# Two attentions: units ordered by heads instead of by query tiles, and two output tiles begun early

### What does this kernel compute?

```python
# first attention (nsa): per head, two of the three branches
o = gates[..., 0, None] * o_cmp + gates[..., 1, None] * o_slc + gates[..., 2, None] * o_win
x = x + from_q_groups(o) @ w_o
...
# second attention (swa)
o = banded_attention(q, k, v, SWA_WINDOW, sinks)
x = x + from_q_groups(o) @ w_o + b_o
...
# after each of them
x = x + conv_ffn(rms_norm_2(x, norm_ffn[i]), ...)
```

### What does the change do?

The units go by heads: for every two pairs of heads, query tiles with long and short key ranges alternate, so that the heads are finished in order. Each attention does the first six of eight slices of output tile 0 ahead of its last unit's turning, the first six of output tile 1 behind the last unit, and then the last two slices of both; the output product's tiles go round four PSUM banks instead of two. In the second attention the last query tile is copied out of PSUM when it is scaled and its rotation is done in steps between units.

```diff
-RING = {"wo_pool": ..., 
+RING = {"nsa_o": [2, 3, 0, 1], "swa_o": [2, 3, 0, 1], "wo_pool": ...,
...
-MERGED = {"nsa_o": 3 * KT, "swa_o": NT * KT + 3 * KT}
...
-NSA_UNITS = [(c, 1 if i >= 2 else 2, m, i) for i in range(NT) for c in range(0, 8, 1 if i >= 2 else 2) for m in range(2)]
-SWA_UNITS = ([(c, 2, 0, i) for i in range(2) for c in range(0, 6, 2)] + [(6, 2, 0, i) for i in range(2)]
-             + [(c, 2, 0, i) for i in range(2, NT) for c in range(0, 8, 2)])
+NSA_UNITS = [(c, 2 if i < 2 else 1, m, i) for n in range(0, KT, 2)
+             for i, c in ((2, n), (3, n), (1, n), (2, n + 1), (3, n + 1), (0, n)) for m in range(2)]
+SWA_UNITS = [(c, 2, 0, i) for c in range(0, KT, 2) for i in (1, 2, 3, 0)]
+
+def merged_at(units, count):
+    at = {}
+    for c, pairs, m, i in units:
+        for r in range(pairs if m == 0 else 0):
+            count += 1
+            at[c + r] = count
+    return at
+
+MERGED = {"nsa_o": merged_at(NSA_UNITS, 0), "swa_o": merged_at(SWA_UNITS, NT * KT)}
+MERGED_LATE = 2
...
# ScalarE, second attention's queries
-                if j == 0:
-                    act.wait_ge(freed, T0["swa"] + 1)
-                    b, bias = TB[:, 0], col("b_v")
+                if j in (0, 9):
+                    act.wait_ge(freed, T0["swa"] + j + 1)
+                    b, bias = TB[:, j // 9], col("b_v") if j == 0 else col("b_q", 7)
...
# VectorE, attention
                 evac(v0)
                 weight(v0)
-                if queries:
-                    queries(2)
                 for v in range(v0, last):
...
+                    if queries and v - v0 in (1, 3, 5, 7):
+                        queries(2 + (v - v0) // 2)
                 output(last - 1)
...
# VectorE, queries(n)
                 if n == 2:
-                    turned(9)
+                    dve.wait_ge(qb_ready, 10)
+                    step.mark(nc.vector.scalar_tensor_tensor(TS, TB[:, 1], -(float(DH) ** -0.5), sn, ALU.mult, ALU.mult))
+                if n == 3:
+                    step.wait()
+                    step.mark(nc.vector.scalar_tensor_tensor(TB[:, 1], TB[:, 1], float(DH) ** -0.5, cs, ALU.mult, ALU.mult))
+                if n == 4:
+                    step.mark(nc.vector.stream_shuffle(TS, TS, swap))
+                if n == 5:
+                    step.wait()
+                    nc.vector.tensor_tensor(QN[:, 7], TB[:, 1], TS, ALU.add).then_inc(q_last, 1)
...
# TensorE
+            def merged_part(stage, j, ks):
+                w, t = W0[stage] + j, T0[stage] + j
+                if ks[0] == 0:
+                    wait_bank(t)
+                    pe.wait_ge(tile_split, w)
+                for k in ks:
+                    if j == 0:
+                        pe.wait_ge(merged, MERGED[stage][k])
+                    mm(psum(BANK[t]), WH[:, w % SPL, k], XH[:, k], start=(k == 0), stop=False)
+                    mm(psum(BANK[t]), WH[:, w % SPL, k], XL[:, k], start=False, stop=False)
+                    ins = mm(psum(BANK[t]), WL[:, w % SPL, k], XH[:, k], start=False, stop=(k == KT - 1))
+                if ks[-1] == KT - 1:
+                    ins.then_inc(tile_used, 1)
...
                 for v in range(v0, last):
                     if v + 2 < last:
                         score(v + 2)
+                    if v + 2 == last:
+                        pe.wait_ge(p_exp, last - 1)
+                        merged_part(stage, 0, range(KT - MERGED_LATE))
                     if v + 1 < last:
                         turn(v + 1)
...
                     output(v)
+                merged_part(stage, 1, range(KT - MERGED_LATE))
+                merged_part(stage, 0, range(KT - MERGED_LATE, KT))
+                merged_part(stage, 1, range(KT - MERGED_LATE, KT))
...
-            linear("nsa_o")
+            linear("nsa_o", first=2)
...
-            linear("swa_o")
+            linear("swa_o", first=2)
```

More of the change, by code:

```diff
@@ L74, in stored @@
     return IN_ORDER[w] if w < len(IN_ORDER) else w
-RING = {"wo_pool": [0, 1, 0, 1, 0, 1, 2, 3], "in": [0, 1, 2, 3, 4, 5, 6], "gu0": [0, 1, 2, 3, 4, 5], "gu1": [0, 1, 2, 3, 4, 5], "swa": [4, 5, 2, 3, 0, 1, 4, 6, 0, 1]}
+RING = {"nsa_o": [2, 3, 0, 1], "swa_o": [2, 3, 0, 1], "wo_pool": [0, 1, 0, 1, 0, 1, 2, 3], "in": [0, 1, 2, 3, 4, 5, 6], "gu0": [0, 1, 2, 3, 4, 5], "gu1": [0, 1, 2, 3, 4, 5], "swa": [4, 5, 2, 3, 0, 1, 4, 6, 0, 1]}
 BANK, HELD, _last = [], [], {}
@@ L337, in build @@
         qb_raw, qb_ready, q_scaled = sem("qb_raw"), sem("qb_ready"), sem("q_scaled")
+        q_last = sem("q_last")
         ff_conv, ff_silu, mid_ready, down_mm = sem("ff_conv"), sem("ff_silu"), sem("mid_ready"), sem("down_mm")
@@ L1498, in scaled @@
                 b = product("swa", j)
-                if j == 0:
-                    nc.vector.tensor_tensor(TB[:, 0], psum(b), rstd[:], ALU.mult).then_inc(freed, 1)
+                if j in (0, 9):
+                    dve.wait_ge(freed, t0 + j)
+                    nc.vector.tensor_tensor(TB[:, j // 9], psum(b), rstd[:], ALU.mult).then_inc(freed, 1)
                 else:
@@ L1592, in channel_major @@
                 for k in range(KT):
-                    if j == 0 and stage in MERGED:
-                        pe.wait_ge(merged, MERGED[stage] + k + 1)
-                    elif j == 0:
+                    if j == 0:
                         pe.wait_ge(xh_ready, X0[stage] + k + 1)
@@ L1630, in second_tile, with linear @@
                 ins.then_inc(tile_used, 1)
-            def linear(stage, n=KT, q=None):
-                for j in range(n):
+            def merged_part(stage, j, ks):
[4 more added lines that the diff above has]
+                for k in ks:
+                    if j == 0:
+                        pe.wait_ge(merged, MERGED[stage][k])
[4 more added lines that the diff above has]
+                    ins.then_inc(tile_used, 1)
+            def linear(stage, n=KT, q=None, first=0):
+                for j in range(first, n):
                     if stage == "in" and j < 2:
@@ L1900, in last_chunk, with attention @@
                 pe.wait_ge(freed, T0["nsa_o"])
-            def attention(units, v0, swa, lead=None, last_tile=None):
+            def attention(stage, units, v0, swa, lead=None, last_tile=None):
                 def score(v):
@@ L1911, in score @@
                     if swa:
-                        pe.wait_ge(freed, T0["swa"] + 2 + c + pairs)
+                        pe.wait_ge(*((q_last, 1) if c == 6 else (freed, T0["swa"] + 2 + c + pairs)))
                     if swa and v == v0 + 1:
@@ L2007, in _ @@
             pe.wait_ge(cs_arg, NT)
-            attention(NSA_UNITS, 0, False, last_chunk)
+            attention("nsa_o", NSA_UNITS, 0, False, last_chunk)
             pe.wait_ge(o_done, len(NSA_UNITS))
-            linear("nsa_o")
+            linear("nsa_o", first=2)
             ffn(0, 3)
@@ L2013, in _ @@
             linear("swa", 9, 4)
-            attention(SWA_UNITS, len(NSA_UNITS), True, None, lambda: channel_major("swa", 9, 10))
+            attention("swa_o", SWA_UNITS, len(NSA_UNITS), True, None, lambda: channel_major("swa", 9, 10))
             pe.wait_ge(o_done, len(NSA_UNITS) + len(SWA_UNITS))
-            linear("swa_o")
+            linear("swa_o", first=2)
             ffn(1, 5)
```

### Where does the old version spend its time?

How to read it: one execution, slowest core, us unless ns; L and a number is a source line. 1 busy time by engine, 2 the same in 40 slices (tenths; PEclk the granted TensorE clock), 3 DMA queues, 4 the chain that set the end, 5 groups by cost and what they waited for, 6 DMA issues and landing times.

```text
span 1654.8 us, 20967 instructions
## 1 busy us (share of the span) xinstructions
PE 1617.8 (98%) x8074; PEld 1271.4 (77%) x8074; DVE 988.4 (60%) x1363; ACT 626.8 (38%) x1225; POOL 640.9 (39%) x417
## 2 busy tenths in 40 slices
PE   8999999999999999999999999999899999999998
PEld 6888667677888666688888888888558888888886
DVE  7987255567835677637555564457853655556444
ACT  4222334434723666533222232334553322222323
POOL 3444311054422332244444444444334544444442
PEclk9999999999999999999999999999999999999998
DMA  7222201042211000023222223223002223233221
GB/s 256 101 90 102 77 20 45 14 186 95 95 65 64 14 2 2 2 76 102 89 102 100 92 102 104 101 88 103 27 1 89 96 96 102 90 102 97 94 102 51
DMA packets 37812, 133.81 MB, mean 81 GB/s; under 512 B 4753, under 2 KB 5201, under 8 KB 37201
## 3 DMA queue, kind: packets, MB, share of 16 engines
q1 hardware_dynamic: 35840, 125.71, 22.2%
q10 hardware_dynamic: 1872, 6.75, 1.1%
HBM read 130.35 MB, written 2.10 MB: 80 GB/s over the span
## 4 chain that ended last, share of the span: by engine, by line
PE 87%; issue 4%; DVE 4%; ACT 2%; POOL 1%; DMA 1%; ACTq 0%; DVEq 0%; POOLq 0%
PE ps L1599 18%; PE ps L1600 18%; PE ps L1601 18%; PE ps L2000 5%; PE ps L2001 5%; PE ps L2002 4%; PE ps L1920 3%; PE ps L1954 3%; PE ps L1935 3%; ACT sb_arena L730 1%; PE ps L1656 1%; PE ps L1686 1%; PE ps L1924 1%; PE ps L1708 1%; POOL sb_w_lo L432 1%
## 5 line engine op out<-in xcount | busy, mean ns | idle before, releaser
L432 POOL TENSOR_TENSOR sb_w_lo<-sb_raw,sb_w_hi 128x1024 fp32r<-128x1024 f32 x226 | 554.8, 2455 | 814.5 <-ACT sb_w_hi L460 789.0
L1599 PE MATMUL ps<-sb_x_hi,sb_w_hi 128*128 128x512 f32 x1368 | 536.5, 392 | 2.2 <-DVE sb_arena L1396 1.8
L1601 PE MATMUL ps<-sb_x_hi,sb_w_lo 128*128 128x512 f32 x1368 | 532.5, 389 | 0.0
L1600 PE MATMUL ps<-sb_x_lo,sb_w_hi 128*128 128x512 f32 x1368 | 532.3, 389 | 0.0
L460 ACT CAST sb_w_hi<-sb_raw 128x1024 fp32r<-128x1024 f32 x226 | 237.8, 1052 | 651.7 <-PE ps L1601 479.0
L1599 PEld LDWEIGHTS ps<-sb_x_hi,sb_w_hi 128*128 128x128 f32 x1368 | 256.8, 188 | 59.2 <-issue 2.9
L1600 PEld LDWEIGHTS ps<-sb_x_lo,sb_w_hi 128*128 128x128 f32 x1368 | 256.9, 188 | 53.7 <-issue 1.2
L1601 PEld LDWEIGHTS ps<-sb_x_hi,sb_w_lo 128*128 128x128 f32 x1368 | 256.8, 188 | 53.6
L1436 DVE TENSOR_TENSOR sb_x_lo<-sb_arena,sb_x_hi 128x512 fp32r<-128x512 f32 x44 | 98.3, 2240 | 104.5 <-ACT sb_x_hi L788 104.5
L2002 PE MATMUL ps<-sb_x_hi,sb_w_lo 128*128 128x512 f32 x336 | 130.7, 389 | 0.0
L2000 PE MATMUL ps<-sb_x_hi,sb_w_hi 128*128 128x512 f32 x336 | 130.7, 389 | 0.0
(11 more groups left out here) (284 smaller groups left out, 1864.6 us busy)
## 6 DMA issues: line engine op xcount, KB each, us to landing
sb_raw<-in_w SPq DMA_DIRECT2D x227, 512.0 KB, 3.2
sb_arena<-in_cmp_w1k ACTq DMA_DIRECT2D x1, 2048.0 KB, 9.5
sb_arena<-in_cmp_w1v ACTq DMA_DIRECT2D x1, 2048.0 KB, 15.4
out<-sb_resid SPq DMA_DIRECT2D x8, 256.0 KB, 2.3
sb_resid<-in_x SPq DMA_DIRECT2D x4, 256.0 KB, 6.6
sb_resid<-in_x ACTq DMA_DIRECT2D x4, 256.0 KB, 7.4
sb_arena<-in_pool_w SPq DMA_DIRECT2D x1, 1024.0 KB, 11.9
sb_arena<-in_invc SPq DMA_DIRECT2D x1, 1024.0 KB, 13.9
```

Of the source, the lines that this page charges most:

```text
L432: nc.gpsimd.tensor_tensor(WL[:, w % SPL], raw[:, w % RAW], WH[:, w % SPL].bitcast(F32), ALU.subtract).then_inc(tile_split, 1)
L1599: mm(out, WH[:, s, k], XH[:, k], start=(k == 0), stop=False)
L1600: mm(out, WH[:, s, k], XL[:, k], start=False, stop=False)
L1601: ins = mm(out, WL[:, s, k], XH[:, k], start=False, stop=(k == KT - 1))
```

### What were the times without the change?

| | us |
|---|---|
| median of 3 runs (1654.16 to 1658.6) | 1657.45 |
| the profiled execution, its own time | 1656.64 |
| its span in the profile | 1654.8 |
| TensorE busy in the span | 1617.8 |
| VectorE busy | 988.4 |
| GpSimd busy | 640.9 |
| ScalarE busy | 626.8 |
| first attention, first scores to the output product | 545.63 to 701.74 |
| second attention, first turned unit to the output product | 1165.06 to 1235.47 |

### Did it help?

The edit hardly moved the run time (+0.23%).

The changed kernel takes 1660.22 us (median of 15 runs, 1658.93 to 1663.36), the kernel before 1656.46 us in the same number of runs (1654.16 to 1658.6): the ratio is 1.0023, with a 95% interval of 1.0016 to 1.0030. The change costs about 3.8 us. The profiled execution has a span of 1658.3 us against 1654.8.

A forecast was written before the change was run, and what follows sets the result against it. TensorE's matmuls bound both attentions, so only its idle time and lowered clock could be won. Gains of 8 and 3.7 us, less 4.6 for weight waits and 0.6, gave about -6.5 us: 1651 us, range 1644.5 to 1657.

The forecast's parts named there:

- The first attention: First attention: mixing gives perhaps 1.5 us and the tail 2.2 us, together about 3.7 us won.
- the weight wait: Third output tile, both attentions: its weights need the first tile's buffer; TensorE stands some 2.3 us each, 4.6 in all.
- mixing long and short units: Between units of the first attention: already nearly dense, so alternating unit lengths gives perhaps 1.5 us.
- the covered waits at its end: End of the first attention: TensorE's idle time, 8.00 - 5.78 = 2.2 us, is won back.
- The fall of the clock: Behind the new waits for the third tile's weights: a clock drop may take one more us; 0.6 in the sum.
- The covered ends: Attention ends: early output slices run during the last exponentials and GpSimd's last merge, covering waits (second attention: 2.11, 1.03 us).
- the strongest way to the other side: Mixed order: each short-long meeting costs TensorE half a microsecond; with both weight waits and clock drops 1660 us, no gain.
- The second attention: First and last stretches of the second attention: idle 3.3 and 3.4 us plus lowered clock; 8 us back, clock included.
- the 2.20 us wait: Second attention, ahead of a turn: TensorE waits 2.20 us while VectorE rotates the last query tile; spreading the rotation removes it.

### Why was the prediction wrong?

The forecast was 1651 us, 6.5 us faster; the kernel became 3.8 us slower. The main cause is the wait that starting two output tiles at once puts behind each attention, and the clock that falls behind it: 7.6 us in the profiled execution, the largest loss in it. Both first tiles hold a weight buffer until the end, so the third tile's weights are cast and split only when the first tile has ended: TensorE waits 2.36 and 2.37 us. The first seven and six matmuls behind the waits then start 0.43 us apart instead of 0.23, at the lower level of the clock, which costs 1.5 and 1.4 us more: from the third tile's start to the second tile of the feed-forward product it is 39.88 and 39.79 us, where the kernel with the old order in the first attention took 38.39 behind a wait of the same length with the clock full. Waits and clock make the 7.6 us, of which the early tiles win back 2.5 ahead of the waits. With the early tiles taken out and the new order kept, the time was 1657.56 us against 1656.56 before, ratio 1.0004 (0.9995 to 1.0014), and the two stretches around the attentions (each from the start of an attention, the second from the query product ahead of it, to the feed-forward product behind it) were 5.1 us shorter than in the changed kernel. With a third buffer for split weights, and two raw buffers instead of four, the waits shrank to 0.9 us in all, the clock stayed full, and the stretches were 6.9 us shorter; the whole time did not fall (1660.67 us), because these buffers made the kernel before slower too (1664.7 us).

The second cause is the mixed order in the first attention, about 2.5 us in the stretch and 2.9 us in waits between its units. With the old order there and all else changed the time was 1656.55 us, ratio 1.0003 (0.9994 to 1.0013). Undoing either part brings the kernel back to level, because the second attention's new order gains 3.5 us. By the stretches: early tiles +5.1, order in the first attention +2.5, order in the second -3.5, which is +4.1 against 3.8 measured. The shares depend on what is undone first: with the early tiles in place the old order took 4.7 us off the first stretch, the clock's fall there among them, and by the whole times undoing either part gives back about the same, 2.7 and 3.7 us. Each of the two kernels is faster than the changed one beyond the intervals (1.0016 to 1.0030 for the changed one), so both losses are shown; which of the two is larger over many executions is not.

Against the terms of the forecast's sum the miss is 10.6 us in the stretches (-6.5 forecast, +4.1 measured). The first attention was to win 3.7 us ahead of the weight wait and lost 1.4: the step that failed most is that mixing long and short units wins time there (1.5 us forecast, 2.5 lost with the new order alone); the covered waits at its end, put at 2.2, gave 1.1. The second was to win 8 and won 4.9. The fall of the clock stood in the sum at 0.6 us and took 2.9. The weight waits, 4.6 us in the sum, measured 4.7.

Point by point:

- The weight wait: forecast as certain, 2.3 us in each attention; measured 2.36 and 2.37. The mechanism and the size were right. What failed was the clock behind it, put at one microsecond that "may" come and at 0.6 in the sum; it took 2.9 us in the two attentions. The forecast itself priced a stretch with such a fall at 1.7 us where it hoped to win it back, and in the kernel before the clock had fallen behind waits of 2.20 and 2.11 us, so the same price for both new waits was at hand. It could not have been certain: in the runs a wait of 2.37 us also left the clock full.

- The covered ends: the forecast had all waits at the ends covered, 2.2 us in the first attention and over 3 in the second. Only the waits for the last exponentials (1.10 and 2.11 us before) and for the start of the first output tile (0.79 and 1.03) went. The last unit's turned weights still wait for VectorE (0.78 and 0.56 us), because the last two products stand between the two early pieces, and in the first attention GpSimd's merge of the last heads was late by 0.47 us. Set against the weight wait, the end of the first attention went from 2.62 to 3.61 us of waiting and that of the second from 3.14 to 2.93.

- The mixing: forecast to win 1.5 us in the first attention, measured a loss of 2.5 with the new order alone; waits for ScalarE went from 2.7 us (6 waits) to 5.5 us (12). The forecast named this as the strongest way to the other side, at half a microsecond for each meeting and 1660 us with weight waits and clock falls, and that is close to what came: 0.41 to 0.58 us at each, and 1660.22 us. It gave 36 chances in 100 to a change within 0.3%, where +0.23% lies, but its sum counted the mixing as a gain. The timeline of the changed kernel shows one such wait on all engines (start, length, engine, line):

```profile
687.99 0.29 PE L1959 MATMUL ps<-sb_masks,sb_identb 128*128 128x128 bf16 x2
...
688.31 1.23 DVE L1362 TENSOR_REDUCE sb_small<-ps 128x2 f32<-128x1024 f32 x1 [0.89 <-PE ps L1959]
...
689.57 0.69 ACT L742 ACTIVATE sb_arena<-ps,sb_small 128x512 f32<-128x512 f32 x1 [1.56 <-DVE sb_small L1362]
...
690.25 0.68 ACT L742 ACTIVATE sb_arena<-ps,sb_small 128x512 f32<-128x512 f32 x1
...
691.53 0.74 PE L1970 MATMUL ps<-sb_ident,sb_arena 128*128 128x128 f32 x5 [0.41 <-ACT sb_arena L754]
```

  The scores of a unit of four key tiles end at 688.28. Maxima, two exponentials and the signals between them take until 691.53, some 3.3 us. In that time TensorE has only the turning and the product of the unit ahead, one of three key tiles, and the next scores; they end at 691.13, 0.4 us too early. Behind another unit of four key tiles there is 0.4 us more work (eight and sixteen records of turning and product instead of six and twelve), and it just fits. So this wait comes at a step from a shorter unit to a longer one. For every two pairs of heads the new order has three waits: two of this kind (0.41 us each), and one of 0.46 where the units with two pairs of heads and two key tiles give way to one with three key tiles. There the unit that waits has no fewer exponentials than the one before it, but TensorE's next scores, which run in the meantime, take 1.1 us instead of 1.8. The old order made three such changes of size in the whole attention (0.69, 0.45, 0.41).

- The second attention: 8 us were forecast ahead of the weight wait, clock included. The clock did come back: it is full inside the attention, where it stood at 0.90 over 17.00 us and 0.91 over 19.00, by estimate some 3.4 us. What did not come is the idle time, of which the forecast wanted some 4.6 us back (8 less 3.4 for the clock): the 2.20 us wait went, but waits of 1.22 and 1.03 us stand near it and two, 0.61 and 0.82, around each of the short units behind, so the waits between units rose from 5.22 to 6.03 us. With the new order alone the second stretch is 3.5 us shorter, about what the clock is worth, and TensorE's waits for exponentials hardly fall; the kernel before and then the one with the order alone (total us, how many, the longest):

```profile
PE ps L1935 <- ACT sb_arena L742: 7.3, 8, 2.2
```

```profile
PE ps L1972 <- ACT sb_arena L754: 6.6, 9, 1.2
```

  With the waits for VectorE at the end, 1.0 us before and 1.6 with the order alone, they come to 8.3 and 8.2 us. The new order cut the long waits into shorter ones, behind which the clock stayed full, and hardly took any away. How much of it is the spread rotation of the last query tile alone was not tried.

### What carries over to other kernels?

Work that is begun early holds its buffers until it ends: before two tiles are opened at once, count when the first buffer comes free and how long its next load, cast and split take. When units with unequal work share a pipeline of fixed depth, a wait can stand at every change of size (here 0.4 to 0.7 us at each), so a sorted order pays for each change once and a mixed one every time. A wait at the end of a dense stretch may cost more than its length, by the clock that falls behind it: here 1.4 to 1.5 us on top of 2.4.

### What did the runs show of the hardware?

Waits of TensorE of nearly the same length were followed by either level of its clock, 2.4 or 1.2 GHz. Behind 2.36 and 2.37 us of the changed kernel the mean granted clock was 0.58 and 0.63 over the next 4 us; behind 2.37 us of the kernel with the old order in the first attention it was 1.00, and behind the same wait of its second attention 0.58. A wait of 2.11 us in the kernel before was followed by eight transposes in 1.93 us, one of 2.09 us at the same place of the kernel with three buffers by the same eight in 1.06. Three waits of 1.10, 0.78 and 1.03 us in a row left the clock full. Whether the clock fell behind a wait of 2.1 to 2.4 us could not be told from the wait's length. At the two levels the matmuls of 512 columns started 0.43 and 0.23 us apart. The Trainium skill, page "TensorE: Matmul & The Clock Gate", section "Wait — 56ns, not 53.3ns?", gives 426.7 and 215.7 ns for this; the trace agrees for the lower level and is some 5% above it at the full one.

Two raw weight buffers instead of four, with three split ones, made the work ahead of the attentions 6.7 us longer, though the packets of the raw tiles' queue took only 21.4% of the 16 DMA engines' span in the profile. The two numbers of buffers were not changed one at a time, so which of them costs the time is open.
